# A decoder layer with mixture of experts: weights laid out by partition, x by columns, expert matrices loaded in pairs

## The diff under test

The host lays the same numbers out in another way, without arithmetic. Every trunk piece is one run of 16 KB for each partition (before: runs of 2 or 4 KB), and two experts' matrices lie together as one run of 32 KB for each partition (before: 16 KB), loaded by one transfer of 4 MB. The parameters, x by columns and the low-rank columns of w_in come as one tensor `head` in three parts; the small weights of GpSimd's nine loads come as one tensor `shared`.

The first projections no longer wait for the norm: lora and rk use x times norm1_g (`h_raw`), and their results are scaled by the reciprocal root on VectorE. The sums of squares go through a diagonal and a product with ones to stand as a row on every partition. The transposes of x and of the parameters are gone. The two low-rank products that use 64 rows each alternate on the upper and lower half of TensorE's rows. In the expert stage the first quad's quarters have other places and another order, and one of four `start_sum` calls follows the count of assignments.

```diff
 @block.sync
-            for t in range(TT):
-                sp.dma_start(x_sb[:, t, :], x[0, t * P:(t + 1) * P, :]).then_inc(s[f"x_in{t}"], 16)
-            (eleven loads of parameter rows)
+            for n, (first, last) in enumerate(HEAD_PARTS):      # 64 + 1024, 1024, 2048 columns
+                sp.dma_start(head_sb[:, first:last], head[:, first:last]).then_inc(s[f"head_in{n}"], 16)
             for n, name in enumerate(PIECES):
+                if name == "lora":
+                    continue
+                if name == "rr":
+                    sp.dma_start(x_sb, x[0].rearrange("(t p) d -> p t d", p=P)).then_inc(s["x_in"], 16)
+                if name == "rv":
+                    sp.dma_start(shared_sb[:], shared).then_inc(s["shared_in"], 16)
...
-                sp.dma_start(piece(name), piece_src[name].rearrange("(k p) c -> p k c", p=P)).then_inc(
+                sp.dma_start(slot(n % TRUNK_SLOTS), trunk[n - 1]).then_inc(loaded[n % TRUNK_SLOTS], 16)
...
             first_quarter(0)
             first_quarter(1)
             wait_drained(sp, "gg0", "gg1")
             first_quarter(2)
-            first_quarter(3)
+            whole_dma(sp, early_place, early_in, 2, 0)
             part_dma(sp, early_half[0], half_in[0], 2, 1, 0, 2, 0)
             sp.wait_ge(full, FULL["gB1b"])
-            matrix(0, 0, 4, 0)
+            second_up(3)
             sp.wait_ge(full, FULL["pB3"])
-            matrix(0, 0, 5, 1)
-            matrix(0, 0, 6, 2)
+            first_quarter(3)
+            second_up(0)
             sp.wait_ge(full, FULL["wo2"])
-            matrix(0, 0, 7, 3)
+            second_up(1)
             sp.wait_ge(full, FULL["wo4"])
-            matrix(0, 0, 8, 0)
+            second_up(2)
             part_dma(sp, early_half[1], half_in[1], 2, 1, 2, 4, 0)
...
-            def load(j, d, c, first):
+            def load(j, d, m, first):
                 i = j * 2 + d
-                sp.wait_ge(s["group_done"], i * 3 + ((c + 4) // QUAD - 2 if c < RING else 1))
-                matrix(j, d, c, sp.snap(first + c % QUAD, min_val=0, max_val=NE - 1))
+                sp.wait_ge(s["group_done"], i * 3 + (m // 2 - 1 if m < 4 else 1))
+                pair(j, d, m, sp.snap(first + m % 2, min_val=0, max_val=NE // 2 - 1))
...
 @block.tensor
-            need("ident_ok", 1)
-            need("par_in", 176)
-            b = open_fill("par")
-            close_fill("par", pe.transpose(b[:, 0:PAR], par_rows[0:PAR, :], ident[0:PAR, 0:PAR]))
-            for n in range(4):
-                (four transposes of xn into each bank)
-            project("lora", need_piece("lora"), 2, 0, hT, KD, source="hT")
+            b = open_fill("lora")
+            for k in range(KD):
+                need("raw_a" if k % 2 else "raw_v", k // 2 + 1)
+                for i in range(2):
+                    mm = pe.matmul(b[:, i * T:(i + 1) * T], head_w(k, i), h_raw[:, k, :],
+                                   start=(k == i == 0), stop=(k == KD - 1), skip_group_check=True)
+            close_fill("lora", mm)
             w = need_piece("rk")
-            for i in range(2):
-                project(f"rk{i}", w, 2, 2 * i, hT, KD)
+            project("rk0", w, 2, 0, h_raw, KD)
+            need("diag_in", TT)
+            b = open_fill("ssb")
+            close_fill("ssb", pe.matmul(b[:, 0:T], ones[:], ssq_diag, start=True, stop=True))
+            project("rk1", w, 2, 2, h_raw, KD)
+            need("hT_ok", 1)
             w = need_piece("rr")
             project("rr0", w, 2, 0, hT, KD)
+            for i in range(2):
+                u, b = open_fill(f"u{i}"), open_fill(f"a{i}")
                 for c in range(2):
+                    ends["u"] = pe.matmul(u[:, c * T:(c + 1) * T], lora_up[0:64, cols], tanh_w, start=True, stop=True)
+                    ends["a"] = pe.matmul(b[:, c * T:(c + 1) * T], lora_up[64:P, cols], lora[64:P, 0, :],
+                                          start=True, stop=True)
...
-            for t in range(TT):
-                start_sum(t, 0)
-                start_sum(t, 1)
+            start_sum(0, 0)
+            start_sum(0, 1)
+            start_sum(1, 0)
...
             close_fill("cs", mm)
+            start_sum(1, 1)
 @block.vector
+            for k in range(0, KD, 2):
+                need(head_part(k), 16)
+                v.tensor_scalar(h_raw[:, k, :], head_x(k), head_sb[:, k:k + 1], None, ALU.mult).then_inc(s["raw_v"], 1)
...
+            v.tensor_tensor(hT[:], h_raw, rstd_row.unsqueeze(1).to_broadcast([P, KD, T]), ALU.mult).then_inc(s["hT_ok"], 1)
```

More of the change, by code:

```diff
@@ L47 @@
 PAR = sum(rows for _, rows in PAR_ROWS)
+PAR_COLS = 64
+SHARED = 3 * BW + 288 + 40 + 8
+HEAD_COLS = PAR_COLS + 4096
 PIECES = ["lora", "rk", "rr", "rv", "aq", "ak", "pool", "av", "gC0", "gC1", "pC",
@@ L52 @@
 TRUNK_SLOTS = 4
-RING = 8
-CHUNKS = 12
+PAIRS = 4
 LEVELS = (2, 4, 8, 16, 32)
 def fill_plan():
-    plan = [("par", 1)] + [(f"hT{n}", 0) for n in range(4)]
-    plan += [("lora", 0), ("rk0", 0), ("rk1", 0), ("rr0", 0)]
-    plan += [("u0", 1), ("u1", 1), ("a0", 1), ("a1", 1)]
+    plan = [("lora", 0), ("rk0", 0), ("ssb", 1), ("rk1", 0), ("rr0", 0)]
+    plan += [("u0", 1), ("a0", 1), ("u1", 1), ("a1", 1)]
     plan += [("rr1", 0), ("rv0", 0), ("rv1", 0), ("ss0", 1), ("ss1", 1)]
@@ L98, with trunk_and_experts @@
 FULL = {n: i + 1 for i, n in enumerate(FILLS)}
-def trunk_and_experts(nc, x, norm1_g, w_in, rwkv_mu, w0, w_decay_up, a0, w_iclr_up, w_gate_up, k_k, k_a, r_k,
-                      lnx_g, lnx_b, pool_w, pool_scale, w_branch, w_out, norm2_g, router_grp_w, router_grp_b,
-                      router_exp_w, router_exp_b, exp_w1, exp_w3, exp_w2, final_norm_g, out):
+def trunk_and_experts(nc, x, head, trunk, shared, exp_w1, exp_w3, exp_w2, final_norm_g, out):
     with ExitStack() as ctx:
@@ L147, in trunk_and_experts @@
         count_inv = sb("count_inv", [P, CT, 16])
[L148 to L153, removed]
+        shared_sb = sb("shared_sb", [P, SHARED])
+        lora_up, gate_up = shared_sb[:, 0:BW], shared_sb[:, BW:2 * BW]
+        poolw = shared_sb[:, 2 * BW:3 * BW].rearrange("p (c d) -> p c d", c=CT)
+        router_w = shared_sb[:, 3 * BW:3 * BW + 288].rearrange("p (k n) -> p k n", k=KD)
+        router_b = shared_sb[:, 3 * BW + 288:3 * BW + 324]
+        g2_rows = shared_sb[:, 3 * BW + 328:SHARED]
+        where.update({name: where["shared_sb"] + 4 * BW * n for n, name in enumerate(("lora_up", "gate_up", "poolw"))})
         small = sb("small", [P, 64])
@@ L234, in trunk_and_experts @@
         assigned = sb("assigned", [P, TT, NE], F32R, over="lora_up", skip=2 * P)
[L237 to L240, removed]
+        late = sb("late", [P, 2 * PIECE], over="va")
+        pair_place = [blk(0, 8), late[:], ring[:, 0:2 * PIECE], ring[:, 2 * PIECE:4 * PIECE]]
+        single_place = [pair_place[n // 2][:, n % 2 * PIECE:(n % 2 + 1) * PIECE] for n in range(2 * PAIRS)]
+        QUARTER_PLACE = (0, 1, 3, 2)
+        early_place = blk(8, 4)
+        early_half = [blk(12, 2), gm[:, 1].rearrange("p k t -> p (k t)")]
         FIRST_BANKS = (6, 5, 7, 6)
-        early_half = [blk(12, 2), gm[:, 1].rearrange("p k t -> p (k t)")]
-        EARLY = 2
         full = ctx.enter_context(nc.semaphore("full"))
@@ L283, in trunk_and_experts, with head_x, head_w, head_part @@
         block = ctx.enter_context(nc.Block())
[L285 to L296, removed]
+        HEAD_PARTS = ((0, PAR_COLS + 1024), (PAR_COLS + 1024, PAR_COLS + 2048), (PAR_COLS + 2048, HEAD_COLS))
+        def head_x(k):
+            at = PAR_COLS + 1024 * (k // 2) + T * (k % 2)
+            return head_sb[:, at:at + T]
+        def head_w(k, tile):
+            at = PAR_COLS + 1024 * (k // 2) + 512 + 256 * (k % 2) + P * tile
+            return head_sb[:, at:at + P]
+        def head_part(k):
+            return f"head_in{min(k // 2, 2)}"
         last_fill = {"lora": "lora", "rk": "rk1", "rr": "rr1", "rv": "rv1", "aq": "aq1", "ak": "ak1", "av": "av1",
@@ L308, in trunk_loads, with expert_pair, pair_at, matrix_at @@
         def trunk_loads(n):
-            return 16 * (n // TRUNK_SLOTS + 1)
+            return 16 * (n // TRUNK_SLOTS + (n % TRUNK_SLOTS > 0))
+        def expert_pair(kind, pair):
+            return (exp_w1, exp_w3, exp_w2)[kind][bass.ds(pair, 1)].rearrange("o p c -> p (o c)")
         def expert_rows(kind, e):
-            return (exp_w1, exp_w3, exp_w2)[kind][0, bass.ds(e, 1)].rearrange("o (p k) c -> p (o k) c", p=P)
-        def chunk_at(j, d, c):
-            if d == 0 and c == CHUNKS - 4:
+            half = expert_pair(kind, e // 2)[:, e % 2 * PIECE:(e % 2 + 1) * PIECE]
+            return half.rearrange("p (k c) -> p k c", k=4 if kind == 2 else 8)
+        def pair_at(j, d, m):
+            n = 0 if d == 0 else 6 * (d - 1) + m + 1
+            return pair_place[n % PAIRS], pair_in[n % PAIRS], j * 48 + 16 * (n // PAIRS + 1 + (n % PAIRS < 2))
+        def matrix_at(j, d, c, e):
+            if d == 0 and c == 1:
```

(149 more changed lines are left out.)

127 lines of the change are left out of this document (43 added, 84 removed).

## The program it belongs to

```python
h = rmsnorm(x, norm1_g)
z = h @ w_in                          # q/k/v, three gates, pool input, RWKV columns (incl. 256 low-rank ones)
y_attn = moba_attention(q, k, v)      # 8 heads x 64, causal, ALiBi
y_rwkv = rwkv7_time_mix(token_shift(z_rwkv, rwkv_mu), ...)
         # decay: w0 + tanh(w_lo) @ w_decay_up;  a: a0 + a_lo @ w_iclr_up;  g: sigmoid(g_lo) @ w_gate_up
y_pool = multiscale_pool(z_pool, pool_w, pool_scale)
merged = sum(sigmoid(gate_b) * (y_b @ w_branch[b]) for b in (attn, rwkv, pool))
x = x + merged @ w_out
h2 = rmsnorm(x, norm2_g)
# top 1 of 4 groups, top 2 of its 8 experts; each expert: (silu(h2 @ w1) * (h2 @ w3)) @ w2
x = x + hier_moe(h2, router weights, exp_w1, exp_w3, exp_w2)     # 32 experts, 3 matrices of 2 MB each
out = rmsnorm(x, final_norm_g)
```

## Baseline

| | before |
|---|---|
| median of 3 runs (lowest to highest) | 812.71 us (811.39 to 812.92) |
| profiled execution | 811.85 us, span 810.1 us, granted clock 0.903 |
| PE busy | 631.7 us (78%) |
| DVE / ACT / POOL busy | 175.2 / 111.2 / 35.2 us |
| DMA moved | 244.79 MB in 36688 packets, mean 302 GB/s |
| chain that ended last | PE 57%, DMA 36%, SPq 3%, issue 2% |

### One profiled run, no edit

How to read it: one execution, slowest core, us unless ns; L and a number is a source line. 1 busy time by engine, 2 the same in 40 slices (tenths; PEclk the granted TensorE clock), 3 DMA queues, 4 the chain that set the end, 5 groups by cost and what they waited for, 6 DMA issues and landing times.

```text
span 810.1 us, 10626 instructions
## 1 busy us (share of the span) xinstructions
PE 631.7 (78%) x4598; PEld 395.6 (49%) x4598; DVE 175.2 (22%) x354; ACT 111.2 (14%) x242; POOL 35.2 (4%) x89
## 2 busy tenths in 40 slices
PE   4999999999999999999837747656656646556565
PEld 4888864999888888574413213213213113122111
DVE  1245656670010325244201001001001001000002
ACT  2233032342001030132000000000000000000002
POOL 5810000010000000000000000000000000000000
PEclk9999999999999999999978878878878869878978
DMA  8942530023423359948999999999999999999993
GB/s 264 364 147 104 183 130 1 4 103 117 148 105 104 118 194 396 382 175 353 428 426 428 430 428 429 427 427 429 429 428 429 430 427 430 428 427 427 429 416 144
DMA packets 36688, 244.79 MB, mean 302 GB/s; under 512 B 2558, under 2 KB 3660, under 8 KB 24748
## 3 DMA queue, kind: packets, MB, share of 16 engines
q1 hardware_dynamic: 36188, 243.31, 73.7%
q0 software_dynamic: 464, 0.94, 0.5%
HBM read 243.20 MB, written 1.05 MB: 301 GB/s over the span
## 4 chain that ended last, share of the span: by engine, by line
PE 57%; DMA 36%; SPq 3%; issue 2%; DVE 1%; ACT 0%; ACTq 0%; POOL 0%; DVEq 0%; POOLq 0%
DMA late_mixer<-in_exp_w_dram 36%; PE ps L533 27%; PE ps L962 9%; PE ps L995 3%; PE ps L865 3%; SPq L330 2%; PE ps L661 2%; SPq L325 2%; PE ps L675 1%; PE ps L686 1%; PE ps L688 1%; PE ps L635 1%; PE ps L976 1%; PE ps L943 1%; PE ps L549 0%
## 5 line engine op out<-in xcount | busy, mean ns | idle before, releaser
L962 PE MATMUL ps<-ring,xg 128*32 128x512 f32 x384 | 133.1, 713 | 60.8 <-DMA arena<-in_exp_w_dram 60.8
L533 PE MATMUL ps<-hT,ring 128*128 128x256 f32 x800 | 175.4, 380 | 0.1
L533 PEld LDWEIGHTS ps<-hT,ring 128*128 128x128 f32 x800 | 152.1, 191 | 22.3 <-issue 1.3
L962 PE MATMUL ps<-arena,xg 128*32 128x512 f32 x336 | 126.0, 730 | 0.0
L962 PE MATMUL ps<-late_scan,xg 128*32 128x512 f32 x112 | 61.7, 714 | 48.8 <-DMA late_mixer<-in_exp_w_dram 48.8
L962 PEld LDWEIGHTS ps<-ring,xg 128*32 128x32 f32 x384 | 32.6, 129 | 111.9 <-issue 111.9
L995 PE MATMUL ps<-ring,hidT 128*32 128x512 f32 x160 | 62.9, 734 | 19.4 <-DMA arena<-in_exp_w_dram 18.5
L962 PE MATMUL ps<-late_mixer,xg 128*32 128x512 f32 x128 | 68.8, 699 | 0.0
L995 PE MATMUL ps<-arena,hidT 128*32 128x512 f32 x184 | 62.9, 716 | 0.0
L1708 DVE TENSOR_TENSOR hid<-silu,ps 128x512 f32<-128x512 f32 x8 | 5.5, 686 | 256.6 <-PE ps L962 256.6
L962 PEld LDWEIGHTS ps<-late_scan,xg 128*32 128x32 f32 x112 | 13.8, 129 | 92.9 <-issue 92.9
(11 more groups left out here) (352 smaller groups left out, 764.9 us busy)
## 6 DMA issues: line engine op xcount, KB each, us to landing
ring<-in_exp_w_dram SPq DMA_DIRECT2D x34, 2048.0 KB, 19.0
arena<-in_exp_w_dram SPq DMA_DIRECT2D x32, 2048.0 KB, 23.1
ring<-in_w_in_dram SPq DMA_DIRECT2D x13, 2048.0 KB, 8.3
late_mixer<-in_exp_w_dram SPq DMA_DIRECT2D x11, 2048.0 KB, 27.8
late_scan<-in_exp_w_dram SPq DMA_DIRECT2D x10, 2048.0 KB, 14.9
ring<-in_w_branch_dram SPq DMA_DIRECT2D x3, 2048.0 KB, 7.9
arena<-in_exp_w_dram SPq DMA_DIRECT2D x12, 512.0 KB, 11.1
ring<-in_w_out_dram SPq DMA_DIRECT2D x2, 2048.0 KB, 7.7
```

Source lines behind the costliest of these rows:

```text
L533: mm = pe.matmul(b[:, i * T:(i + 1) * T], w[:, k, (c0 + i) * P:(c0 + i + 1) * P], rhs[:, k, :], start=(k == 0), stop=(k == nk - 1))
L962: mm = pe.matmul(ps[strip(e), 4 + g, :], xg[b][:, k, strip(e)], w[:, k, :], start=(k == 0), stop=(k == KD - 1))
```

## Expected

TensorE bounds the kernel to about 365 us, then the weight stream. 812.7 - 4.5 (head, low-rank products, closing sum) - 2 (expert stream) = 806.2 us, range 802.0 to 810.0.

## On the chip

The edit saved 1.5% of the run time.

The changed kernel takes 798.9 us (median of 4 runs, 797.59 to 801.39) against 812.05 us before: a ratio of 0.985 with a 95% interval of 0.983 to 0.9871, so 10.5 to 13.8 us less. The forecast was 806.2 us with 802.0 to 810.0.

The account below looks back on a forecast made before the run.

Parts of the forecast that it names:

- The frame: Whole kernel: TensorE bounds up to about 365 us, then the weight stream; an earlier trunk moves the end by as much.
- of 9 us some 3 are left: Head: projection starts near 5 us, not 14.01; after waits for rk, squares and hT, some 3 of 9 us remain.
- The low-rank products: After the first projections: running the low-rank products side by side saves about 1 us.
- The moved part of the closing sum: Closing sum: its moved half saves up to 0.5 us.
- The stream: Expert stream: runs of 32 KB in place of 16 KB thin out a per-run cost, 0.5% of 425 us, 2 us.
- Faster trunk loads gain nothing: Trunk: faster loads by themselves gain nothing, since their slots were full in time.
- The rival: Expert stream: 4 MB loads 1.5% slower or leaving gaps cost 6 to 7 us, ending near 815 us; chance of slower 0.04.
- the head's term: Start of the kernel: some 3 us of the 9 us earlier start survive, within 4.5 us with the two small moves.

Follow-up runs that it names:

- the second one of the change: The changed kernel, unchanged, timed and traced again beside three variants on one chip: 799.03 us, ratio 0.985; its trace spans 796.8 us.

## Looking back

### Why the prediction was right in direction and too small in size

**The main cause.** The time fell because TensorE's first projection starts at 4.9 us and no longer at 14.0 us, and because most of that lead survives to the end; with the start of before put back into the changed kernel (x by rows, the wait for the identity, the transposes, the norm ahead of the projections) it took 804.46 us against 799.03 us, 5.4 of the 12.2 us. The second cause is the layout of the expert weights: runs of 32 KB for each partition let the saturated stream move 432 GB/s where 16 KB runs move 428; with the expert weights back in 16 KB runs the kernel took 801.63 us (2 MB transfers) or 802.67 us (4 MB transfers), 2.6 or 3.6 us more. The third is two small moves on TensorE, the low-rank products side by side and one part of the closing sum moved: about 1.8 us by the traces, 2.4 us by the medians when both are undone (801.42 us, on another chip). Together this is 10 to 11 of the 12.2 us. Two traces, the kernel before and the second one of the change, show the whole way: their spans differ by 13.3 us, of which 9.0 are there at the second quad's first products (7.0 from the start, 1.0 and 0.9 from the two small moves), 2.5 come in the stream, and 1.6 in the last 24 products, which ran at a granted clock of 0.76 before and of 1.00 in the change. That last part is not shown to be an effect of the change: another trace of the same changed kernel ran them at 0.77.

**The frame held.** The prediction said that TensorE bounds the trunk, and that the DMA stream bounds the experts and is released by TensorE's progress, so that an earlier trunk moves the end by as much. In the changed kernel the first quad's w3 products start 7.4 us earlier in one trace and 8.6 us in the other, and the second quad's first products 7.8 and 9.0 us earlier. Nothing of the lead was given back in the stream.

**The step that failed: "of 9 us some 3 are left".** The start itself was foreseen (near 5 us; it was 4.9 us). But the prediction had TensorE wait for data after that: for rk (the piece of w_in that is projected second), for the sum of squares, by 1 to 2 us, and for hT (the normalised x by columns), which it took to be the gate near 22 us. The error lies in TensorE's own work. A projection of 512 columns by 256 tokens stands in the trace as 64 records of 0.22 us, two for each call of the program. Counted as 32, the low-rank and rk projections seem to last 10.7 us together; in the kernel before they would then have ended at 14.0 + 10.7 = 24.7 us, some 3 us after the 22 us at which hT was expected, and that is the forecast's 3 us. They last 21.3 us. The prediction does not write its count down; its figures fit this one. The longer work covers the delays: in the changed kernel the squares were done at 19.4 us, before TensorE's need at 21.3 us, and hT at 27.1 us, before its need at 28.6 us. The data themselves came later than forecast: rk near 14.2 us for 12.5 (it is the third and fourth megabyte of the queue, not the fifth), x at 16.9 us for 15, hT 5 us later. What was really lost is the pace of the head's own parts (the low-rank projection took 8.6 to 9.0 us instead of 7.1), 0.4 to 0.6 us of waiting for rk, and 0.4 us for the product with ones. At the low-rank products the lead was 42.4 - 35.4 = 7.0 us, not 3. Here they begin, in the kernel before and in the second trace of the changed one:

```profile
42.39 1.34 PE L563 MATMUL ps<-bkn,lora_up 64*128 64x256 f32 x5
```

```profile
35.42 0.48 PE L559 MATMUL ps<-bkn,shared_sb 64*128 64x256 f32 x1
```

**The low-rank products, forecast 1 us: right.** The two products that use 64 rows each, one after the other before and side by side now, take 2.9 us in the trace before (42.39 to 45.28) and 1.9 us in those after.

**The moved part of the closing sum, forecast up to 0.5 us: too small.** One call of four was moved, not half. The lead over the kernel before grows by 0.86 us at this place. Before, the four parts (3.7 us) stood ahead of the count of assignments, and TensorE then waited 0.84 us for the selection; one part now runs in that wait. With the part put back the 0.84 us wait is back too.

**The stream, forecast 2 us: close, somewhat small.** The prediction said that longer runs thin out a cost per run, and gave 0.5%. The rate rose from 428 to 432 GB/s, 0.9%, and the stage from the second quad to the last takes 349.7 us instead of 352.2, 2.5 us less. The transfer size did nothing: with 16 KB runs, transfers of 2 and of 4 MB both moved 428 GB/s. That it is a fixed cost per run is not shown by a run of its own, but the sizes fit: by an estimate, such a cost taken from the step between runs of 2 KB (386 GB/s) and of 16 KB (428) would give 431 GB/s for 32 KB. The Trainium skill (DMA: Bandwidth & Descriptors, Where 436 GB/s comes from) puts the ceiling of the 16 ports at 435.2 GB/s. The 432 GB/s over 350 us here agree with it (a window as short as 20 us reads up to 437, at a DMA share of 1.02), and, as an estimate from that figure of the Trainium skill, under 1% is left in this stage.

**Faster trunk loads gain nothing: right but for the first piece.** With the trunk pieces back in 2 KB runs the kernel took 798.42 us against 799.03 us, although its queue needs 30036 packets instead of 15444. TensorE waits for no piece of the trunk but the first, and for that one 0.6 us longer (1.23 against 0.60 us); a loss of this size does not show in the total.

**The rival did not come.** The strongest way to slower was that 4 MB transfers run slower or leave gaps. The DMA share stays at 1.00 to 1.02 from 380 to 750 us, and there is no gap.

**The range was too narrow at its lower end** because the head's term alone was off by 4 us (3 forecast, 7.0 measured), and also because one kernel's executions differ. Two traces of the changed kernel differ by 2.9 us in span: about 1 us in the trunk's scan (about 97 to 176 us) and 1.6 us in the last products, which ran at a granted clock of 0.77 in one and of 1.00 in the other. What makes the scan take 78.4 to 80.5 us in kernels that do not differ in it was not found.

### What to carry to other kernels

Price the work that is available during a wait in the same records in which the trace gives its duration. A wait that is covered by 21 us of products is not a wait, and a calculation in data alone will find one. When a stream is the bound of a later stage and is released by the progress of an earlier one, microseconds at the very start of the kernel are worth nearly full price at the end (6.2 us at the low-rank products, 5.3 to 5.4 us in the time). In a saturated stream look at the run length; between transfers of 2 and 4 MB the size made no difference. The layout of loads that are hidden can be left alone.

### What the runs showed of the hardware that was not expected

- A load into 128 partitions at a DMA share of one moved 428 GB/s with 16 KB runs and 432 GB/s with 32 KB runs. With 2 KB runs it moved 386 GB/s in the kernel before (22 to 36 us) and 388 GB/s in the changed kernel with its trunk pieces back in 2 KB runs (28 to 36 us). From 2 to 16 KB the step is 11%, from 16 to 32 KB it is 0.9%, and it was still worth 2.5 us.
- Small loads seem to cost more than their bytes when the DMA engines are full. In the kernel before, while GpSimd's nine loads (0.9 MB together, issued from 10.2 to 16.3 us) were under way, the core's DMA engines moved 274 GB/s from 14 to 22 us, at a DMA share of 1.06. The changed kernel with its trunk pieces back in 2 KB runs, which does not have these nine loads, moved 398 GB/s there at a share of 1.05.
- A 4 MB transfer in 32 KB runs seems to be 128 packets: the two layouts with 4 MB transfers differ by 20436 - 15444 = 4992 packets, which is 39 transfers of 128.
- After the last wait for weights the granted clock was 0.77 in one execution of the changed kernel and 1.00 in the other, and the same eight products took 4.79 or 3.70 us. Over all traces it was 0.76 to 0.79 in the three with expert runs of 16 KB and 1.00 in four of the five with runs of 32 KB; the cause stays open.
- The instruction on GpSimd that writes the identity, for which TensorE waited in the kernel before, ran at 9.9 us, with 8.9 us of idle time before it; in the change it ran at 12.4 us, with 11.4 us of idle time before it. The profile puts neither down to a releaser. The change no longer has TensorE wait for it at the start.
